# Six groups of squares set around a first tap, one evacuation set ahead of a low part, six turnings moved by one or two places

## The chip, the cores and the metric

The kernel runs on the eight cores of one Trainium2 chip. Every core runs the same program on its own rows, and no core waits for another. The metric is the device time of the slowest core, in microseconds (us). In the names below PE is TensorE (matmuls), PEld its weight loads, DVE VectorE, ACT ScalarE, POOL GpSimd, and SP the engine that issues the DMAs. PSUM is the memory that PE writes; ACT and DVE read it.

## What is computed

One inference step of a decoder trunk: a normalization, one input projection, two groups of heads, an output projection, and a gated feed-forward layer. In the reference the part that matters here is this:

```python
hn = rmsnorm(x, norm1[l])
proj = hn @ w_in[l]
xr, yr, qkv_raw, z, rest = jnp.split(proj, SPLITS[:4], axis=-1)
...
xc, rc_new = causal_conv(xr, rg_conv_s[l], rg_conv_w[l])
...
qkv, gc_new = causal_conv(qkv_raw, gdn_conv_s[l], gdn_conv_w[l])
qkv = jax.nn.silu(qkv.astype(jnp.float32))
q, k, v = jnp.split(qkv, [D_QK, 2 * D_QK], axis=-1)
...
k = l2norm(k.reshape(B, T, GDN_HEADS, GDN_DK))
...
g = -jnp.exp(gdn_A_log[l]) * jax.nn.softplus(a_raw + gdn_dt_bias[l])
```

`causal_conv` is a sum of four shifted copies of its input, each times its own weight (four taps). `l2norm` divides a key by the root of the sum of its squares, so the squares of every key have to be summed. The decays `exp(gc_i - gc_j)` come from running sums of `g`.

## The kernel before, in words

A core holds 1032 columns: 1024 positions of the prompt and 8 new tokens. The input projection has twelve large tiles (`BIG`), each 128 features wide: keys `k0 k1`, recurrent branch `x0`, keys `k2 k3`, `x1`, then values and the rest of `x`. They are units u = 0 to 11, so u = 2 is the first x tile and u = 3 the third key tile.

One large tile on PE is 24 steps: three column groups of 344 columns (n), eight contraction blocks each (f). A step is three matmuls (lines 124 to 126): a weight is split into a high and a low part, and so is the input. The steps of all tiles have one running number, `at = 24*u + 8*n + f`; tile 3 begins at 72, tile 4 at 96. Three tables by that number put other PE work between the steps: `TURN_AT` (turnings of keys, `turn_stat`, line 663), `DECAY_AT` (decay products, `decay`, line 674) and `GRAM_AT`. The gate products of x0 (line 701) are put beside tile 4, from step 97.

What a tile needs from the other engines, each with its own in-order instruction list:

- ACT makes the high part of a weight (`high_part`, line 1003), DVE the low part (`low_part`, line 409).
- When PE is done with a tile, DVE moves it from PSUM into a raw buffer (`evacuate`, lines 1386, 1391, 1392); ACT then makes the first tap (`first_tap`, line 1055 for x, 1058 for keys), DVE the other three (`convolve`, line 1401), and for keys ACT applies silu (line 1062).
- Keys of head h are turned on PE by `turn_stat(k)`, k = 0 to 11, three calls a head: two of four chunks of 128 positions, one of the eight new tokens alone. k = 0, 1, 2 are head 0, k = 3, 4, 5 head 1. The first six use PSUM banks 6 and 7 in turn.
- ACT squares and sums what was turned (`square_keys(k)`, line 1081), and counts `sqk`.

Two waits tie these together. `turn_stat(k)` waits, from k = 2, until `sqk` is k - 1, as it writes the bank that `square_keys(k - 2)` reads. `decay(0)` and `decay(1)` use the same banks and wait for `sqk` 5 and 6; later decays wait for the exponentials on ACT (`exp_decay`, line 1069). Each decay also needs its rows from POOL (`decay_rows`, line 1839), which start once DVE has `g` (line 1512). `first_tap(2)` waits for `evacuate(2)`.

The order of each engine is written out by hand; nothing is scheduled by a planner. On ACT the six groups of squares stand after `first_tap(2)`. On DVE `evacuate(2)` stands after `low_part(4)`, the low part for tile 4.

Of the kernel before, what the change touches and what calls it, by code (L numbers as in the profile page):

```python
# [108 lines left out]
def f32(ap):  # L109
    return ap.bitcast(F32)  # L110
# [18 lines left out]
def build(nc, i, o, scratch):  # L129
# [148 lines left out]

    TURNS = 3 * H
    FIRST_TURNS = 6  # L280
    TURN_AT = {74 + 2 * k: k for k in range(6)} | {122: 6, 124: 7, 126: 8, 141: 9, 143: 10, 145: 11}
    DECAY_AT = {86: 0, 88: 1, 90: 2, 91: 3, 93: 4, 95: 5, 114: 6, 116: 7, 118: 8}
    GRAM_AT = {149 + 4 * c: c for c in range(MT)}
    SUMS_AT = 185
# [47 lines left out]
    def big_bank(u, n):  # L332
        return psum[:, 3 * (u % 2) + n, 0:GROUP]

    def rows_of(m):
        return P if m < NC else LS
# [4 lines left out]
    def chunks_of(k):  # L341

        part = k % 3
        return range(4 * part, min(4 * part + 4, MT))

    def turn_bank(k):

        return 6 + k % 2 if k < FIRST_TURNS else 7 - k % 2
# [50 lines left out]
    def raw_part(eng, u):  # L399

        eng.wait_ge(w_in[u % NA], 16 * (u // NA + 1))
        w_raw, lo, hi = ring[u % NA]
        return w_raw[:, :, :], hi[:, :, :], lo[:, :, :]

    def low_part(eng, u):

        w_raw, w_hi, w_lo = raw_part(eng, u)
        eng.wait_ge(hi_done, u - 1)
        eng.tensor_tensor(w_lo, w_raw, f32(w_hi), ALU.subtract).then_inc(lo_done, 1)  # L409

    def conv_dst(u):
        kind, h = TILES[u]
        return {"k": kk, "v": vv}[kind][:, h, :] if kind != "x" else rb_xc[:, :]

    def taps(u, q):
        return conv_w[:, raw_index(u), q:q + 1]
# [32 lines left out]
    with nc.Block() as block:  # L449
# [118 lines left out]
        def _(eng):  # L568
# [7 lines left out]
            def contract(u, n, f):  # L576

                a, m = GROUPS[n]
                _, lo, hi = ring[u % NA]
                mm = mm3(eng, big_bank(u, n), hi[:, f, :], lo[:, f, :], ht[:, 0, f, a:a + m], ht[:, 1, f, a:a + m],  # L580
                         f == 0, f == KT - 1)
                if f == KT - 1:
                    mm.then_inc(proj, 1)
# [46 lines left out]
            def turn_gates():  # L630
                eng.wait_ge(gt_done, 3)
                for m in range(MT):
                    n = rows_of(m)
                    mm = eng.matmul(psum[0:n, 6, m * 2 * H:(m + 1) * 2 * H], gt[:, toks(m)], sum8[0:4 * H, :],
                                    start=True, stop=True)
                mm.then_inc(gate_proj, 1)
# [14 lines left out]
            def turn_stat(k):  # L651

                h = k // 3
                eng.wait_ge(silu_done, h + 1)
                if k == 0:
                    eng.wait_ge(graw_done, 1)
                elif k in (FIRST_TURNS, FIRST_TURNS + 1):
                    eng.wait_ge(e_exp, NC + k - FIRST_TURNS)
                elif k > 1:
                    eng.wait_ge(sqk, k - 1)  # L660
                for c in chunks_of(k):
                    at = c % 4 * P
                    mm = eng.transpose(psum[0:rows_of(c), turn_bank(k), at:at + P], kk[:, h, key_cols(c)], ident)
                mm.then_inc(ktr, 1)
# [39 lines left out]
            for u in range(2, NBIG):  # L704
                unit_ready(u)
                eng.wait_ge(evac_done, u - 1)
                for n in range(3):
                    for f in range(KT):
                        at = 3 * KT * u + KT * n + f
                        if (u, n, f) == (2, 1, 4):  # L710
                            turn_gates()
                        if at in TURN_AT:
                            turn_stat(TURN_AT[at])
                        if at in DECAY_AT:
# [285 lines left out]
        def _(eng):  # L1000
            def high_part(u):
                w_raw, w_hi, _ = raw_part(eng, u)
                eng.activation(w_hi, w_raw, ACT.Copy).then_inc(hi_done, 1)  # L1003

            def first_high(u, part, sem):

                eng.wait_ge(sem, 16)
                w_raw, _, hi = ring[u]
                eng.activation(hi[:, part, :], w_raw[:, part, :], ACT.Copy).then_inc(first_hi[u], 1)
# [37 lines left out]
            def first_tap(u):  # L1047

                kind, j = TILES[u]
                eng.wait_ge(evac_done, u + 1)  # L1050
                eng.wait_ge(hist_done, u + 1)
                if kind == "x":
                    if j:
                        eng.wait_ge(rg_vec, SCAN * j)
                    eng.activation(conv_dst(u), raw[u % 2][:, 0:WC], ACT.Identity, scale=taps(u, 0),  # L1055
                                   bias=rg_par[:, 0, j:j + 1]).then_inc(tap0, 1)
                else:
                    eng.activation(conv_dst(u), raw[u % 2][:, 0:WC], ACT.Copy, scale=taps(u, 0)).then_inc(tap0, 1)  # L1058

            def silu(u):  # L1060
                eng.wait_ge(conv, 3 * (u + 1))
                eng.activation(conv_dst(u), conv_dst(u), ACT.Silu).then_inc(silu_done, 1)
# [11 lines left out]
            def square_keys(k):  # L1074

                eng.wait_ge(ktr, k + 1)
                if k:
                    eng.wait_ge(sqk, k)
                for c in chunks_of(k):
                    n, h = rows_of(c), k // 3  # L1080
                    ins = eng.activation(junk[0:n, c % 4, :], psum[0:n, turn_bank(k), c % 4 * P:c % 4 * P + P],
                                         ACT.Square, accum_out=ssk[0:n, c, h:h + 1])
                ins.then_inc(sqk, 1)
# [56 lines left out]

            silu(0)
            silu(1)
            high_part(5)
            first_tap(2)
            for k in range(FIRST_TURNS):
                square_keys(k)
            for c in range(6):
                exp_decay(c)

# [198 lines left out]
        def _(eng):  # L1348
# [29 lines left out]
            def evacuate(u):  # L1378

                row = raw[u % 2]  # L1380
                if u >= 2:
                    eng.wait_ge(conv, 3 * (u - 1))
                    eng.wait_ge(state_done, 2 * (u - 1))
                b = 3 * (u % 2)
                eng.wait_ge(proj, 3 * u + 2)
                eng.tensor_tensor(row[:, HIST:HIST + 2 * GROUP].rearrange("p (n m) -> p n m", m=GROUP),
                                  psum[:, b:b + 2, 0:GROUP],
                                  rs_b[:, 0:2 * GROUP].rearrange("p (n m) -> p n m", m=GROUP), ALU.mult)
                a = 2 * GROUP
                eng.wait_ge(proj, 3 * u + 3)  # L1390
                eng.tensor_tensor(row[:, HIST + a:S0], big_bank(u, 2)[:, 0:SEQ - a], rs_b[:, a:SEQ], ALU.mult)
                eng.tensor_tensor(row[:, S0 + HIST:W], big_bank(u, 2)[:, SEQ - a:T - a], rs_b[:, SEQ:T],  # L1392
                                  ALU.mult).then_inc(evac_done, 1)

            def convolve(u, *which):
                eng.wait_ge(tap0, u + 1)
                dst = conv_dst(u)
                for q in which or (1, 2, 3):
                    if q > 1:
                        eng.wait_ge(conv, 3 * u + q - 1)  # L1400
                    eng.scalar_tensor_tensor(out=dst, in0=raw[u % 2][:, q:q + WC], scalar=taps(u, q), in1=dst,  # L1401
                                             op0=ALU.mult, op1=ALU.add).then_inc(conv, 1)
# [112 lines left out]
            eng.tensor_scalar(rg_calc[:, 0:2, :], rg_par[:, 1:3, :], 0.5, None, ALU.mult)  # L1515
            eng.tensor_scalar(rg_calc[:, 2, :], acc[:, MT * H:], 2.0, None, ALU.mult)
            eng.tensor_scalar(rg_calc[:, 3, :], acc[:, MT * H:], -4.0, None, ALU.mult).then_inc(prefix, 1)
            low_part(eng, 4)
            evacuate(2)
            convolve(2)  # L1520
            low_part(eng, 5)
            evacuate(3)
# [515 lines left out]
```

## Time and profile before

| what | value |
|---|---|
| three runs | 456.59, 457.2, 471.67 us, median 457.2 |
| the profiled execution | 456.13 us, span of its slowest core (core 4) 454.3 us |
| spans of the eight cores | 449.3 to 454.3 us |
| PE busy | 418.7 us, 92% of the span |
| DVE, ACT, POOL busy | 235.3, 176.3, 75.4 us |
| chain that ended last | PE 79%, DVE 10%, ACT 4%, issue 3%, DMA 2% |

The profile follows one execution on core 4, the slowest. Its span runs from the first to the last instruction; the rest of the time of the execution lies around the span. In the timeline a row is one instruction or several of one kind in a row; the time in brackets is how long the engine sat idle before it, and what it waited for. "PEclk" is the share of full clock that PE was granted. Its busy tenths in forty slices stand at 9 in most of the span; the granted clock falls in the seventh slice, between 68 and 80 us.

### The profile page before, as it was taken

To read this page: it belongs to the slowest core of one execution; us is meant where nothing else is said; L and a number is where in the kernel's file an instruction comes from. 1 tells how busy PE (TensorE), PEld (TensorE's weight loads), DVE (VectorE), ACT (ScalarE), POOL (GpSimd) and SP (SyncE) were. 2 spreads that over 40 slices of the span, in tenths; PEclk is the share of its full clock that TensorE was granted. 3 is DMA by queue.
4 is the path that set the end of the run, shared out by engine and by line. 5 is a ranking of instruction groups with operands and counts; after the bars stand their busy time and mean duration, and the time that the engine had idled before them with its cause. 6 is when DMAs were issued, how large, how long until landed. Compare 5 with 4: busy or idle time off the path is not lost.

```text
span 454.3 us, 7927 instructions; the slowest of 8 cores (449.3 to 454.3 us)
## 1 busy us (share of the span) xinstructions
PE 418.7 (92%) x3160; PEld 397.3 (87%) x3160; DVE 235.3 (52%) x459; ACT 176.3 (39%) x396; POOL 75.4 (17%) x129
## 2 busy tenths in 40 slices
PE   0999996999999999999988979799999999999993
PEld 0998885788999999999977868699999999999993
DVE  0991587154798499997889645754111111110002
ACT  2960656459614832544363477422300000021110
POOL 0313019100101260001538232310000000000000
PEclk9999996999999999999999999989999999999998
DMA  7852010001102133037900980559998888700001
GB/s 193 263 195 92 1 48 1 13 35 47 48 13 64 52 106 114 28 140 162 351 22 2 320 290 1 183 191 317 299 324 291 290 281 285 276 1 0 1 1 49
DMA packets 29252, 61.23 MB, mean 135 GB/s; under 512 B 12448, under 2 KB 14752, under 8 KB 29216
## 3 DMA queue, kind: packets, MB, share of 16 engines
q1 hardware_dynamic: 29216, 60.73, 41.1%
q8 instruction: 25, 0.41, 0.4%
q14 instruction: 11, 0.09, 0.1%
HBM read 58.53 MB, written 2.19 MB: 134 GB/s over the span
## 4 chain that ended last, share of the span: by engine, by line
PE 79%; DVE 10%; ACT 4%; issue 3%; DMA 2%; POOLq 0%; POOL 0%; DVEq 0%; SPq 0%; ACTq 0%
PE psum L971 18%; PE psum L988 9%; PE psum L124 8%; PE psum L125 8%; PE psum L126 8%; PE psum L742 4%; PE psum L701 3%; PE psum L879 3%; PE psum L800 2%; PE psum L788 2%; DMA xs<-in_x_t 2%; PE psum L748 2%; PE psum L674 2%; PE psum L773 2%; PE psum L686 1%
## 5 line engine op out<-in xcount | busy, mean ns | idle before, releaser
L124 PE MATMUL psum<-ht,w_hi 128*128 128x344 f32 x288 | 102.3, 355 | 12.5 <-DVE w_lo L1353 12.5
L125 PE MATMUL psum<-ht,w_hi 128*128 128x344 f32 x288 | 93.6, 325 | 0.0
L126 PE MATMUL psum<-ht,w_lo 128*128 128x344 f32 x288 | 93.4, 324 | 0.0
L971 PE MATMUL psum<-hfs,plain 128*128 128x136 f32 x704 | 81.9, 279 | 0.0
L971 PEld LDWEIGHTS psum<-hfs,plain 128*128 128x128 f32 x704 | 81.7, 190 | 0.0
L124 PEld LDWEIGHTS psum<-ht,w_hi 128*128 128x128 f32 x288 | 55.6, 193 | 16.0 <-issue 14.4
L125 PEld LDWEIGHTS psum<-ht,w_hi 128*128 128x128 f32 x288 | 55.7, 193 | 3.1 <-issue 1.9
L126 PEld LDWEIGHTS psum<-ht,w_lo 128*128 128x128 f32 x288 | 55.5, 193 | 0.0
L1774 DVE TENSOR_TENSOR gu<-psum,rs_own 128x272 f32<-128x272 f32 x22 | 9.7, 442 | 63.4 <-PE psum L971 63.4
L988 PE MATMUL psum<-hh,plain 128*128 128x136 f32 x352 | 42.1, 279 | 0.0
L988 PEld LDWEIGHTS psum<-hh,plain 128*128 128x128 f32 x352 | 41.4, 190 | 0.0
L1330 ACT ACTIVATE sg<-gu 128x136 f32<-128x136 f32 x22 | 7.0, 317 | 71.8 <-DVE gu L1774 71.8
L1750 DVE TENSOR_TENSOR xo<-xo,psum 128x136 f32<-128x136 f32 x16 | 4.7, 295 | 47.1 <-PE psum L988 39.2
L742 PE MATMUL psum<-xq,plain 128*128 128x140 f32 x192 | 24.4, 284 | 0.0
L742 PEld LDWEIGHTS psum<-xq,plain 128*128 128x128 f32 x192 | 23.4, 190 | 0.0
L1401 DVE SCALAR_TENSOR_TENSOR kk<-raw,conv_w,kk 128x1035 f32<-128x1035 f32 x12 | 15.6, 1297 | 7.4 <-ACT kk L1058 7.2
L1826 POOL COPY states<-raw 128x3 f32<-128x3 f32 x12 | 4.3, 360 | 90.2 <-DVE raw L1392 90.2
L1401 DVE SCALAR_TENSOR_TENSOR rb_xc<-raw,conv_w,rb_xc 128x1035 f32<-128x1035 f32 x12 | 16.4, 1370 | 4.1 <-ACT rb_xc L1055 4.0
L446 POOL TENSOR_TENSOR uu<-cst,d_all 128x512 f32<-128x512 f32 x8 | 10.3, 1288 | 43.9 <-PE psum L773 43.9
L788 PE MATMUL psum<-uu,mp 128*96 128x96 f32 (+2 forms) x192 | 15.7, 225 | 1.9 <-DVE uu L1585 1.5
L788 PEld LDWEIGHTS psum<-uu,mp 128*96 128x96 f32 (+2 forms) x192 | 13.2, 138 | 4.9 <-DVE uu L1585 1.7
L409 DVE TENSOR_TENSOR w_lo<-w_raw,w_hi 128x1024 fp32r<-128x1024 f32 x10 | 13.9, 1389 | 6.1 <-ACT w_hi L1003 6.1
(244 smaller groups left out, 684.1 us busy)
## 6 DMA issues: line engine op xcount, KB each, us to landing
plain<-in_w SPq DMA_DIRECT2D x86, 512.0 KB, 5.4
w_raw<-in_w SPq DMA_DIRECT2D x10, 512.0 KB, 3.3
xs<-in_x_t SPq DMA_DIRECT2D x8, 516.0 KB, 7.8
w_raw<-in_w SPq DMA_DIRECT2D x2, 384.0 KB, 10.1
xo<-in_x_t SPq DMA_DIRECT2D x1, 544.0 KB, 9.9
out_y<-hf SPq DMA_DIRECT2D x2, 272.0 KB, 2.6
rg_w<-in_rg_w SPq DMA_DIRECT2D x1, 512.0 KB, 5.3
scratch_a<-uu SPq DMA_DIRECT2D x32, 16.0 KB
```

The lines of the kernel that those rows point to most:

```text
L124: pe.matmul(out, w_hi, x_hi, start=start, stop=False)
L125: pe.matmul(out, w_hi, x_lo, start=False, stop=False)
L126: return pe.matmul(out, w_lo, x_hi, start=False, stop=stop)
L409: eng.tensor_tensor(w_lo, w_raw, f32(w_hi), ALU.subtract).then_inc(lo_done, 1)
L446: return eng.tensor_tensor(by_block(out), by_block(over(diag, P)), compact[:, t - 1, :, :].unsqueeze(2).to_broadcast([P, H, NB, BL]), ALU. ...
L701: eng.matmul(psum[:, gate_bank(j, n, q), 0:m], rg_w[:, j, q, :], rb_xc[:, a:a + m], start=True, stop=True).then_inc(gate_mm, 1)
L742: mm = eng.matmul(small_bank(u), plain[home(u)][:, f, :], xq[:, f, :], start=f == 0, stop=f == KT - 1)
L788: mm = eng.matmul(psum[0:n, 3, h * P + first:(h + 1) * P], mp[:, h, 0:n], inverse(t)[:, h, first:], start=True, stop=True)
L879: mm = eng.matmul(bank(b, P, NO), plain[home(u)][:, f, :], mixs[f], start=f == 0, stop=f == KT - 1)
L971: mm = eng.matmul(bank(2 * (f % 2) + q, P, NO), plain[home(u)][:, d, :], hfs[:, d, :], start=d == 0, stop=d == KT - 1)
L988: mm = eng.matmul(bank(4 + d % 2, P, NO), plain[home(u)][:, n % KT, :], hh[:, f, :], start=f == 0, stop=f == FT - 1)
L1401: eng.scalar_tensor_tensor(out=dst, in0=raw[u % 2][:, q:q + WC], scalar=taps(u, q), in1=dst, op0=ALU.mult, op1=ALU.add).then_inc(conv, 1)
```

## The change

Three orders change; no instruction is added, taken away or altered.

```diff
-    TURN_AT = {74 + 2 * k: k for k in range(6)} | {122: 6, 124: 7, 126: 8, 141: 9, 143: 10, 145: 11}
+    TURN_AT = {73: 0, 75: 1, 77: 2, 79: 3, 82: 4, 84: 5} | {122: 6, 124: 7, 126: 8, 141: 9, 143: 10, 145: 11}
...
             silu(0)
             silu(1)
+            square_keys(0)
             high_part(5)
+            square_keys(1)
+            square_keys(2)
+            square_keys(3)
             first_tap(2)
-            for k in range(FIRST_TURNS):
-                square_keys(k)
+            square_keys(4)
+            square_keys(5)
             for c in range(6):
                 exp_decay(c)
...
+            evacuate(2)
             low_part(eng, 4)
-            evacuate(2)
             convolve(2)
```

The turnings of heads 0 and 1 stood ahead of steps 74, 76, 78, 80, 82 and 84. The first four now stand ahead of 73, 75, 77 and 79; the last two stay.

On ACT, around the first tap of x0, before (L1062 silu, L1003 high part of tile 5, L1055 first tap, L1081 squares, L1069 exponentials):

```order
L1062 ACTIVATE kk<-kk 128x1035 x2
L1003 ACTIVATE w_hi_97<-w_raw_95 128x1024
L1055 ACTIVATE rb_xc<-raw_111,rg_par,conv_w 128x1035
L1081 ACTIVATE junk,ssk<-psum 128x128 x8
L1081 ACTIVATE junk,ssk<-psum 8x128
L1081 ACTIVATE junk,ssk<-psum 128x128 x8
L1081 ACTIVATE junk,ssk<-psum 8x128
L1069 ACT_TABLE_LOAD
L1069 ACTIVATE uu<-psum 128x512 x6
```

And now:

```order
L1062 ACTIVATE kk<-kk 128x1035 x2
L1081 ACTIVATE junk,ssk<-psum 128x128 x4
L1003 ACTIVATE w_hi_97<-w_raw_95 128x1024
L1081 ACTIVATE junk,ssk<-psum 128x128 x4
L1081 ACTIVATE junk,ssk<-psum 8x128
L1081 ACTIVATE junk,ssk<-psum 128x128 x4
L1055 ACTIVATE rb_xc<-raw_111,rg_par,conv_w 128x1035
L1081 ACTIVATE junk,ssk<-psum 128x128 x4
L1081 ACTIVATE junk,ssk<-psum 8x128
L1069 ACT_TABLE_LOAD
L1069 ACTIVATE uu<-psum 128x512 x6
```

One group of squares now stands ahead of the high part and three more groups ahead of the tap; the last two follow it, and no table load is added.

On DVE, after the steps that make `g`, before (L409 low part of tile 4, L1386 to L1392 the evacuation of tile 2, L1401 the taps of x0):

```order
L1516 TENSOR_SCALAR rg_calc<-sp 128x4
L1517 TENSOR_SCALAR rg_calc<-sp 128x4
L409 TENSOR_TENSOR w_lo_93<-w_raw_92,w_hi_94 128x1024
L1386 TENSOR_TENSOR raw_111<-psum,rs_b 128x688
L1391 TENSOR_TENSOR raw_111<-psum,rs_b 128x336
L1392 TENSOR_TENSOR raw_111<-psum,rs_b 128x8
L1401 SCALAR_TENSOR_TENSOR rb_xc<-raw_111,conv_w,rb_xc 128x1035 x3
```

And now, where the added lines make every line number behind ACT's part four larger:

```order
L1520 TENSOR_SCALAR rg_calc<-sp 128x4
L1521 TENSOR_SCALAR rg_calc<-sp 128x4
L1390 TENSOR_TENSOR raw_111<-psum,rs_b 128x688
L1395 TENSOR_TENSOR raw_111<-psum,rs_b 128x336
L1396 TENSOR_TENSOR raw_111<-psum,rs_b 128x8
L409 TENSOR_TENSOR w_lo_93<-w_raw_92,w_hi_94 128x1024
L1405 SCALAR_TENSOR_TENSOR rb_xc<-raw_111,conv_w,rb_xc 128x1035 x3
```

The three instructions of the evacuation have changed places with the low part.

On PE, at the start of tile 3, the difference (L663 is a turning, L124 to L126 a step):

```order
 L125 MATMUL psum<-ht,w_hi_103 128x344
 L126 MATMUL psum<-ht,w_lo_102 128x344
-L124 MATMUL psum<-ht,w_hi_103 128x344
-L125 MATMUL psum<-ht,w_hi_103 128x344
-L126 MATMUL psum<-ht,w_lo_102 128x344
 L663 MATMUL psum<-cst,kk 128x128 x4
 L124 MATMUL psum<-ht,w_hi_103 128x344
```

The first turning comes one step earlier, and with it the next three; the step that left here stands again between the turnings k = 3 and k = 4. DVE's other rows, POOL's and SP's keep their order.

## Rows read from the trace of the kernel before

**Rows 1.** The page's chain that ended last: share of the span by engine.
```profile
PE 79%; DVE 10%; ACT 4%; issue 3%; DMA 2%; POOLq 0%; POOL 0%; DVEq 0%; SPq 0%; ACTq 0%
```

**Rows 2.** Chain of waits in order of time: start us, us, what.
```profile
66.82 1.98 DVE w_lo L409
...
70.10 1.25 ACT rb_xc L1055
71.35 1.04 ACT junk L1081 x8
```

**Rows 3.** PE's timeline, core 4: start, us, line, operation, count, idle before and releaser.
```profile
64.41 0.60 PE L663 MATMUL psum<-cst,kk 128*128 128x128 f32 x4
...
65.31 0.32 PE L124 MATMUL psum<-ht,w_hi 128*128 128x344 f32 x1
...
65.78 0.60 PE L663 MATMUL psum<-cst,kk 128*128 128x128 f32 x4
...
72.52 0.37 PE L663 MATMUL psum<-cst,kk 128*8 128x128 f32 x1 [5.20 <-ACT junk L1081]
...
78.11 0.27 PE L663 MATMUL psum<-cst,kk 128*8 128x128 f32 x1
...
79.16 1.02 PE L674 MATMUL psum<-uu,cst 128*128 128x512 f32 x2
...
89.52 1.32 PE L701 MATMUL psum<-rb_xc,rg_w 128*128 128x346 f32 x4
```

**Rows 4.** Stretches: us, then PE, PEld, DVE, ACT, POOL busy, clock, DMA share, GB/s.
```profile
67.33:72.52 5.19, 0.00 (x0) 0.03 (x1) 3.87 (x5) 2.33 (x10) 5.19 (x5) 0.71 0.00 0
72.52:76.13 3.61, 3.61 (x15) 3.55 (x15) 3.54 (x3) 2.08 (x15) 3.61 (x5) 0.50 0.02 5
```

**Rows 5.** ACT's timeline, core 4.
```profile
61.62 2.03 ACT L1062 ACTIVATE kk<-kk 128x1035 f32<-128x1035 f32 x2
63.55 1.04 ACT L1003 ACTIVATE w_hi<-w_raw 128x1024 fp32r<-128x1024 f32 x1
...
75.51 0.28 ACT L1081 ACTIVATE junk<-psum 128x128 f32<-128x128 f32 x1 [1.44 <-PE psum L663]
...
76.43 0.22 ACT L1081 ACTIVATION_READ_ACCUMULATOR junk<-psum 128x1 f32 x1
...
78.96 1.28 ACT L1069 ACT_TABLE_LOAD   x1
```

**Rows 6.** DVE's timeline, core 4.
```profile
66.72 2.07 DVE L409 TENSOR_TENSOR w_lo<-w_raw,w_hi 128x1024 fp32r<-128x1024 f32 x1
68.72 0.86 DVE L1386 TENSOR_TENSOR raw<-psum,rs_b 128x688 f32<-128x688 f32 x1
...
71.39 4.87 DVE L1401 SCALAR_TENSOR_TENSOR rb_xc<-raw,conv_w,rb_xc 128x1035 f32<-128x1035 f32 x3 [1.32 <-ACT rb_xc L1055]
...
81.27 0.88 DVE L1386 TENSOR_TENSOR raw<-psum,rs_b 128x688 f32<-128x688 f32 x1 [3.04 <-PE psum L126]
```

**Rows 7.** POOL's timeline, core 4: the rows of decays 0 to 3, then 4 to 7.
```profile
66.67 5.02 POOL L1839 TENSOR_TENSOR uu<-cst,g 128x512 f32<-128x512 f32 x4 [9.89 <-DVE g L1512]
...
74.12 6.01 POOL L1839 TENSOR_TENSOR uu<-cst,g 128x512 f32<-128x512 f32 x4
```

**Rows 8.** A short wait in PE's timeline, core 4.
```profile
128.62 1.16 PE L686 MATMUL psum<-kk 128*128 128x128 f32 x8 [0.56 <-DVE uu L1431]
```

**Rows 9.** The stretch around that wait, columns as in rows 4.
```profile
128.00:152.00 24.00, 23.44 (x162) 21.89 (x162) 19.44 (x46) 7.22 (x10) 1.66 (x4) 1.00 0.17 37
```

**Rows 10.** Spans and mean granted clock of the two slowest cores.
```profile
core 4: 454.3 us, clock 0.986
...
core 6: 453.9 us, clock 0.978
```

**Rows 11.** PE's timeline, core 6: the first turning and the first decay.
```profile
63.03 0.60 PE L663 MATMUL psum<-cst,kk 128*128 128x128 f32 x4
...
77.27 1.02 PE L674 MATMUL psum<-uu,cst 128*128 128x512 f32 x2
```

## The prediction

> **What bounds the kernel now.** I read the chain that ended last first: PE holds 79% of it, DVE 10% and ACT 4% [rows 1]. So the kernel ends sooner only where PE stops waiting, or where the chain has left PE for DVE and ACT. PE's list of waits, read next, has its longest wait after the start at a turning, and the timeline shows it: the turning of the eight new tokens of head 0 (k = 2) starts at 72.52 after 5.20 us of idle, ended by ACT's squares [rows 3]. The chain of waits, read backward from there, tells why ACT was late: DVE's low part for tile 4 from 66.82, the evacuation of tile 2 behind it, ACT's first tap from 70.10, and only then, from 71.35, the squares that PE waits for [rows 2]. The squares did not need the tap; they stood behind it in ACT's list. Their input was there: the turnings k = 0 and 1 had started at 64.41 and 65.78 [rows 3], and ACT, whose high part of 1.04 us began at 63.55 [rows 5], had nothing to do until the tap.
>
> The reader is to see a second cost in the table by stretches: while PE ran nothing the granted clock averaged 0.71, and in the next 3.61 us it was 0.50, the lower level of 1.2 GHz [rows 4]. PE paid for the wait twice.
>
> **What the wait costs in all.** At full clock a full turning and two steps take 65.78 - 64.41 = 1.37 us, a step 65.78 - 65.31 = 0.47 us, and a turning of eight tokens with two steps 79.16 - 78.11 = 1.05 us [rows 3]. Between turning 0 and decay 0 stand four of the first and two of the last: 4 x 1.37 + 2 x 1.05 = 7.58 us. The trace took 79.16 - 64.41 = 14.75 us. The excess is 7.17 us on core 4: 5.20 of idle, 1.8 for half of 3.61 us at half clock, and 0.2 at the seam.
>
> **The moved squares and turnings.** On core 4, with each turning where it now stands:
>
> - Turning 0 comes one step earlier, at 63.94. Its input, head 0 after silu, is ready: both silus together end at 63.65 [rows 5], the first near 62.6. Turning 1 follows at 65.31, turning 2 at 66.68, turning 3 at 67.73.
> - A full turning takes 0.60 [rows 3], so squares 0 can start near 64.55. A group of four squares took 76.43 + 0.22 - 75.51 = 1.14 us [rows 5]; they end at 65.7. Turning 2 wants them by 66.68: no wait.
> - The high part now stands behind them and runs to 66.75 (1.04 [rows 5]). Squares 1 end at 67.9. Turning 3 waits for them; from the end of squares to a turning's start went 72.52 - 72.39 = 0.13 us [rows 2, 3]. It starts at 68.0, a new wait of 0.3 us.
> - The three steps and one turning to turning 4 take 1.37 + 0.47 = 1.84, so it is at 69.9, turning 5 at 71.2 and decay 0 would be at 72.3.
> - On ACT squares 2 (one square) are done before turning 3 is (68.6); squares 3 end at 69.75. The tap takes 1.25 [rows 2] and ends at 71.0, squares 4 at 72.15. Decay 0 wants squares 4: 72.15 + 0.13 = 72.3. PE and ACT meet there, with nothing to spare and nothing lost.
>
> So decay 0 goes from 79.16 to 72.3: 6.9 us earlier. The new wait has its bounds: nothing at the low end (7.2 gained), and 0.3 + 1.25, a whole tap in front of squares that PE waits for, at the high end (5.6 gained). I take 0.3, as it comes from durations of the same instructions. The high part before squares 1 costs no more than this wait; without turnings 0 to 3 moved one step up, it would be smaller still.
>
> **The evacuation ahead of the low part.** Its three instructions took some 1.3 us, from 68.72 until just before the tap at 70.10 [rows 2, 6]. It now starts at 66.72 in place of 68.72 and ends at 68.1, before ACT gets to the tap at 69.75: the tap waits for nothing. Left behind the low part it would have ended near 70.1, and the tap with squares 4 and 5 would have been 0.35 late. The low part, 2.07 us [rows 6], now ends at 70.1; tile 4 on PE needs it near 82, so it costs nothing. Behind it on DVE stand the taps of x0, which wait for ACT's first tap in any case: from 71.0 they take 4.87 [rows 6], to 75.9, where before they ended at 76.26. The gate products need them; those started at 89.52 [rows 3] and come at 82.6. That cover is 6.7 us, and were it gone PE would wait at step 97.
>
> **POOL and SP.** POOL starts its rows of decays when DVE has g, at 66.67, unchanged; a row takes 5.02 / 4 = 1.25 us, later 6.01 / 4 = 1.5 [rows 7]. Row 0 is ready at 67.9, decay 0 comes at 72.3. Row 4 is ready at 74.12 + 1.5 = 75.6; decay 4 stands seven steps and four decays behind decay 0, 72.3 + 7 x 0.47 + 4 x 0.9 = 79.2 (an estimate; a decay's row shows 1.02, and its end lies under the next step [rows 3]). Nothing is moved past a DMA: SP's order stays, and its loads of later weights wait for PE, so they move with it.
>
> **The clock.** The clock fell with PE standing still [rows 4]. A wait of 0.56 us at 128.62 left it at 1.00 over the next 24 us [rows 8, 9]. So I put 0.3 us at no cost in clock. Against this change speaks the Trainium skill, "TensorE: Matmul & The Clock Gate", section "A second HAM failure mode: psum-queue depth-cycling": it tells of a kernel whose PE idled only briefly but often between groups of matmuls, and whose clock went to and fro between its levels. By that rule PE, meeting ACT at turning 3 and again at decay 0, would be at the low level once more, and the sum would be 5.1 in place of 6.9. The row of the 0.56 us wait does not bear it out, though that wait stands alone.
>
> **The sum.** After decay 0 all that PE does waits for PE, or for engines that wait for PE: before, DVE stood idle 3.04 us for PE at the next evacuation [rows 6]. So the 6.9 us should hold to the end: 454.3 - 6.9 = 447.4 on core 4. Core 6, at 453.9 [rows 10], took 77.27 - 63.03 = 14.24 us for the same stretch [rows 11], 6.66 too many; less 0.3, it ends at 447.5. The slowest core so gains 6.8. The profiled execution took 456.13, 1.8 more than its span: 449.3 after. The two runs that lie together, 456.59 and 457.2, are 0.8 above it in the mean, so I forecast **450.0 us** for a middle run. Its own range is 448.5 to 451.5.
>
> **Rivals.**
> - *The clock falls all the same* (8 in 100). The new waits come twice within 5 us. Half of some 3.6 us is lost again: 450.0 + 1.8 = 452. For it: the fall before [rows 4]. Against it: the wait of 0.56 us [rows 8, 9]. "A second HAM failure mode: psum-queue depth-cycling" of the Trainium skill, named above, would have it so.
> - *The wait only moves* (6 in 100), so that the change doesn't do what it says: the squares behind the high part, or the tap ahead of squares 4, hold PE for the high end of the bound, 1.55 instead of 0.3, and the low clock follows: 450.0 + 1.25 + 1.8 = 453. Against it: the rows add up to a wait five times smaller.
> - *DVE becomes the bound* (8 in 100). DVE gains only 0.4 us on the taps of x0 while PE gains 6.9. It then makes the low part for tile 5 to 78.0 and begins the evacuation of tile 3, which PE's second column group now frees near 74.4 (81.27 - 6.9). What was 3.04 us of idle is 3.6 us of delay. PE ends tile 3 near 82.1 and the last piece has to wait for that, so a margin of about 3.2 us is left (82.1 less 78.0 and 0.88). If DVE is later than that, each us goes into tile 4 and its gates; half of the gain gone gives 453.5, all of it 457.
> - *Slower: PE waits for POOL's rows* (2 in 100). Decay 4 stands behind row 4 of POOL, which shares its time with DVE's low part and taps; PE's list stops at that decay, and tiles 3 and 4 are behind it. The margin is 79.2 - 75.6 = 3.6 us. The gain is used up when row 4 comes 10.5 us late, that is, when five rows at 1.25 to 1.5 us take two and a half to three times as long; at four times (some 20 us late) the kernel loses 9.5 and stands at 466. Against it: the low part is beside POOL's rows before and after, and nothing else new meets them.
> - *More than forecast* (4 in 100): over 2% needs 9.1 us, and the whole excess was 7.2 on core 4.
>
> The forecast has the other 72 in 100. About 2%, 9 us, is what a measurement of this kernel can tell from no change; the forecast is 1.5% and so within it. Faster by over 2%: 4 in 100; slower by over 2%: 2 in 100; within: 94. The range reaches from 447.8, the whole excess gained and a run as short as the profiled one, to 453.5, which takes in the clock, the wait that moves, and half of what DVE could take.
>
> **What would show it.** Right: no wait over 1 us at any turning; clock 1.00 from 63 to 90 us; ACT's first tap behind the fourth group of squares, starting near 69.8; decay 0 some 8.4 us after turning 0 on every core; PE's gate products 6.9 us earlier, and every later stage by as much. Wrong: an idle row before turning 3 or decay 0 of over 1 us, a granted clock of 0.50 in that stretch, a decay that waits for POOL, a gate that waits for DVE's taps, or a later stage that is not as much earlier as decay 0.

## The result, and the profile after

The change runs in 450.28 us (median of four runs, 450.18 to 450.79) against 456.89 us for the kernel before (four runs). The ratio is 0.988, with a 95% interval of 0.985 to 0.991: 1.2% faster, within the 2% that one measurement tells from no change, but not zero. The profiled execution took 450.31 us, and its slowest core, now core 3, has a span of 448.5 us; before it was 456.13 and 454.3. (Ratios leave disturbed runs out; so medians and highest times can hold runs that a ratio does not.)

The page of after, its busy times and its chain by engine:

```profile
PE 419.2 (93%) x3160; PEld 397.7 (89%) x3160; DVE 235.7 (53%) x459; ACT 176.6 (39%) x396; POOL 78.0 (17%) x129
...
PE 83%; DVE 8%; ACT 3%; issue 3%; DMA 2%; POOLq 0%; POOL 0%; DVEq 0%; SPq 0%; ACTq 0%
```

PE's busy time is what it was; its share of the chain went from 79% [rows 1] to 83%, and DVE and ACT gave that up. PE's timeline of after on core 4 (start, us, line, operation, count, and in brackets the idle before) shows where:

```profile
62.72 0.60 PE L663 MATMUL psum<-cst,kk 128*128 128x128 f32 x4
...
65.48 0.27 PE L663 MATMUL psum<-cst,kk 128*8 128x128 f32 x1
...
66.61 0.63 PE L663 MATMUL psum<-cst,kk 128*128 128x128 f32 x4
...
70.93 1.02 PE L674 MATMUL psum<-uu,cst 128*128 128x512 f32 x2
...
81.28 1.32 PE L701 MATMUL psum<-rb_xc,rg_w 128*128 128x346 f32 x4
```

The turning of the eight new tokens, which had 5.20 us of idle before it [rows 3], follows its step at 65.48 with nothing in brackets. From turning 0 to decay 0 it is 70.93 - 62.72 = 8.21 us where [rows 3] give 14.75. The first gate product stands 81.28 - 70.93 = 10.35 us behind decay 0, as before (89.52 - 79.16 = 10.36): what was gained at decay 0 is still whole there. The table by stretches (us, then PE, PEld, DVE, ACT and POOL busy, granted clock, DMA share, GB/s), core 4:

```profile
63.00:70.00 7.00, 7.00 (x51) 6.66 (x50) 4.38 (x12) 6.20 (x33) 6.04 (x8) 1.00 0.23 78
70.00:81.50 11.50, 11.50 (x54) 8.60 (x53) 8.61 (x7) 5.82 (x14) 7.50 (x5) 1.00 0.00 0
```

PE is busy throughout and its clock stays at 1.00, the level of 2.4 GHz, where it stood at 0.71 and 0.50 [rows 4]. ACT on the same core:

```profile
63.35 0.28 ACT L1081 ACTIVATE junk<-psum 128x128 f32<-128x128 f32 x1 [2.43 <-PE psum L663]
...
64.37 1.07 ACT L1003 ACTIVATE w_hi<-w_raw 128x1024 fp32r<-128x1024 f32 x1
...
68.29 1.27 ACT L1055 ACTIVATE rb_xc<-raw,rg_par,conv_w 128x1035 f32<-128x1035 f32 x1
...
71.06 1.28 ACT L1069 ACT_TABLE_LOAD   x1
```

The wait has changed sides: ACT now sits 2.43 us for PE's first turning, and the tap comes behind four groups of squares.

A table over all cores says more than core 4 alone. "Stretch" is from the start of tile 3 to decay 0, "rest" from decay 0 to the core's last instruction, both in us and read from the traces:

| core | stretch before | after | rest before | after |
|---|---|---|---|---|
| 0 | 16.55 | 8.75 | 376.4 | 376.7 |
| 1 | 13.86 | 8.69 | 375.2 | 376.1 |
| 2 | 13.66 | 8.71 | 375.1 | 376.0 |
| 3 | 13.88 | 8.70 | 375.2 | 376.7 |
| 4 | 15.74 | 8.68 | 375.2 | 375.9 |
| 5 | 13.83 | 8.70 | 375.2 | 377.0 |
| 6 | 15.18 | 8.73 | 376.6 | 374.3 |
| 7 | 13.95 | 8.69 | 375.1 | 375.9 |

The stretch is 8.7 us everywhere: 5.0 to 7.8 us were won, 5.9 in the mean. The rest got longer on seven cores, by 0.3 to 1.8 us. The first column has two kinds of core: on cores 0 and 4 PE waited 5.2 us at the turning, on the six others 3.7, since PE came there some 1.5 us later: its clock had already fallen once near 55 us, in tile 2. (From a short wait of PE for ACT, 0.37 us long and at 43 to 47 us on every core, to tile 3 it takes 16.05 us on cores 0 and 4 and 17.6 on the six others.) Core 6 waited 3.7 us too, but its clock stayed low for longer. The time to the start of tile 3, 60.4 to 63.5 us before and 59.2 to 63.2 after, differs from core to core by more than the rest does; no run here looks into the part ahead of that wait.

On five of the seven the lengthening begins near 262 us. PE's two longest waits of after, core 3 (us in total, times, longest):

```profile
PE psum L124 <- DVE w_lo L1357: 11.4, 1, 11.4
PE psum L748 <- ACT uu L1211: 2.7, 1, 2.7
```

The first is the start of the kernel. The second, where PE turns values and ACT (behind an exponential and its table load) has not copied out their bank, was there before on every core with the same length. The timeline at it, core 3 of after, and then the table by stretches around it:

```profile
264.88 1.01 PE L748 MATMUL psum<-cst,vv 128*8 128x128 f32 x4 [2.66 <-ACT uu L1211]
```

```profile
262.00:269.00 7.00, 4.34 (x28) 3.66 (x27) 1.92 (x6) 5.63 (x17) 1.37 (x1) 0.76 0.38 135
```

And core 3 of the kernel before:

```profile
270.46 0.60 PE L748 MATMUL psum<-cst,vv 128*8 128x128 f32 x4 [2.66 <-ACT uu L1207]
```

```profile
269.00:276.00 7.00, 5.54 (x53) 4.91 (x54) 2.64 (x9) 5.66 (x22) 0.34 (x1) 1.00 0.22 89
```

The wait is the same 2.66 us. Before, the clock stayed at 1.00 behind it and four turnings took 0.60; after, it was 0.76 in the mean of the stretch and they took 1.01. Followed by landmarks, core 3 is 5.55 us ahead up to there and 4.06 behind it: 1.5 us are gone. Cores 0, 4, 5 and 7 lose 1.3 to 1.5 us at the same place, cores 1 and 2 0.9 us near 225 us; core 6, whose clock fell there before and no longer does, wins 1.5. Core 0 first wins 1.0 near 232 us, where its clock fell before.

Over all cores the rest goes with the number of falls of the granted clock to 0.50 between decay 0 and 440 us. With one fall it is 375.1 to 375.2 (six cores of before) and 374.3 (core 6 of after); with two it is 376.4 and 376.6 (cores 0 and 6 of before) and 375.9 to 377.0 (seven cores of after). PE's idle time behind decay 0 did not grow: 11.0 to 11.4 us in sum before, 10.6 to 11.4 after. So the clock, not a wait, took part of the gain back.

### The profile page after: what moved, and what is told of

It reads as the page before. It is cut to its first block, busy times and chain, and to the rows that moved or that the text cites. A ratio compares the mean times of both kernels' runs of the same rounds, so it can differ in the third digit from the quotient of the medians.

```text
span 448.5 us, 7927 instructions; the slowest of 8 cores (444.6 to 448.5 us)
## 1 busy us (share of the span) xinstructions
PE 419.2 (93%) x3160; PEld 397.7 (89%) x3160; DVE 235.7 (53%) x459; ACT 176.6 (39%) x396; POOL 78.0 (17%) x129
## 4 chain that ended last, share of the span: by engine, by line
PE 83%; DVE 8%; ACT 3%; issue 3%; DMA 2%; POOLq 0%; POOL 0%; DVEq 0%; SPq 0%; ACTq 0%
PE psum L971 18%; PE psum L124 9%; PE psum L988 9%; PE psum L125 9%; PE psum L126 9%; PE psum L742 4%; PE psum L701 3%; PE psum L879 3%; PE psum L800 2%; PE psum L788 2%; PE psum L748 2%; DMA xs<-in_x_t 2%; PE psum L674 2%; PE psum L773 2%; PE psum L686 1%
## 5 line engine op out<-in xcount | busy, mean ns | idle before, releaser
L124 PE MATMUL psum<-ht,w_hi 128*128 128x344 f32 x288 | 101.8, 354 | 11.4 <-DVE w_lo L1357 11.4
L126 PE MATMUL psum<-ht,w_lo 128*128 128x344 f32 x288 | 93.4, 324 | 0.0
L124 PEld LDWEIGHTS psum<-ht,w_hi 128*128 128x128 f32 x288 | 55.5, 193 | 14.9 <-issue 13.3
L126 PEld LDWEIGHTS psum<-ht,w_lo 128*128 128x128 f32 x288 | 55.4, 192 | 0.0
L1405 DVE SCALAR_TENSOR_TENSOR rb_xc<-raw,conv_w,rb_xc 128x1035 f32<-128x1035 f32 x12 | 17.4, 1450 | 5.3 <-ACT rb_xc L1055 5.2
L701 PE MATMUL psum<-rb_xc,rg_w 128*128 128x346 f32 (+1 forms) x48 | 17.0, 457 | 0.0
```

The costliest lines, as they stand in the source:

```text
L124: pe.matmul(out, w_hi, x_hi, start=start, stop=False)
L126: return pe.matmul(out, w_lo, x_hi, start=False, stop=stop)
L701: eng.matmul(psum[:, gate_bank(j, n, q), 0:m], rg_w[:, j, q, :], rb_xc[:, a:a + m], start=True, stop=True).then_inc(gate_mm, 1)
```

## The experiments

**Which of the three edits carries it.** Four kernels, each compared with the kernel before. First, ACT's order alone, with PE's and DVE's as before:

```diff
             silu(1)
+            square_keys(0)
             high_part(5)
+            square_keys(1)
+            square_keys(2)
+            square_keys(3)
             first_tap(2)
-            for k in range(FIRST_TURNS):
-                square_keys(k)
+            square_keys(4)
+            square_keys(5)
```

> The kernel before with ACT's new order alone: the squares around the first tap, the evacuation and the turnings as before. Theory (the wait of 5.2 us stood in ACT's list, the squares behind the tap): the wait at turning 2 goes, a wait of 0.3 us comes at turning 3, and decay 0 follows turning 0 by some 8.4 us in place of 14.75 on core 4; some 6 us faster than before at the slowest core's decay 0, 450.5 to 452 us. Rival (DVE's low part ahead of the evacuation is the cause, as the chain of waits begins there): the squares alone gain little, turning 2 still waits 3 us or more, 455 us or later.

Measured: 450.31 us, ratio 0.986 (0.981 to 0.992), 0.2 us under the range expected. PE's and ACT's timelines, core 4:

```profile
67.48 0.27 PE L663 MATMUL psum<-cst,kk 128*8 128x128 f32 x1
...
72.75 1.10 PE L674 MATMUL psum<-uu,cst 128*128 128x512 f32 x2
```

```profile
70.31 1.27 ACT L1055 ACTIVATE rb_xc<-raw,rg_par,conv_w 128x1035 f32<-128x1035 f32 x1
```

No idle before the turning, decay 0 9.0 to 9.1 us behind tile 3's start on all cores. This edit alone brings the gain: the time is that of the whole change. The moved turnings take another 0.3 us off the stretch (it is 8.7 with them, in the fourth kernel below too), too little for the time to show.

Second, the evacuation alone:

```diff
-            low_part(eng, 4)
             evacuate(2)
+            low_part(eng, 4)
             convolve(2)
```

> The kernel before with DVE's new order alone: evacuation 2 ahead of the low part. Theory: the tap and the squares behind it come some 2 us earlier, so the wait at turning 2 falls from 5.2 to 3.3 us on cores like core 4 and from 3.7 to 1.8 on the others; 2 us faster, up to 3.6 where the clock no longer falls: 453 to 455 us. Rival (the evacuation carries the gain): the wait at turning 2 goes, 450 to 451 us.

Measured: 454.2 us, ratio 0.994 (0.991 to 0.997). PE's timeline on core 0, then the stretch:

```profile
68.15 0.37 PE L663 MATMUL psum<-cst,kk 128*8 128x128 f32 x1 [3.21 <-ACT junk L1081]
...
75.66 1.02 PE L674 MATMUL psum<-uu,cst 128*128 128x512 f32 x2
```

```profile
68.00:75.00 7.00, 6.85 (x30) 6.68 (x31) 5.79 (x4) 3.86 (x28) 7.00 (x7) 0.58 0.01 2
```

With the low part out of ACT's way the tap comes 2 us sooner, and so do the squares behind it: a wait of 3.21 on core 0, 1.72 on core 4. Part of the chain of [rows 2] was cut, but squares behind a tap still hold PE. The clock still falls there on five cores (0, 3, 4, 6, 7). On cores 1, 2 and 5 it does not, though they wait 1.7 us like core 4, and their stretch is 10.7 us where core 4 has 12.25. Core 1:

```profile
68.00:75.00 7.00, 6.98 (x41) 5.68 (x41) 5.45 (x5) 5.24 (x25) 7.00 (x7) 1.00 0.00 0
```

Third, the turnings alone:

```diff
-    TURN_AT = {74 + 2 * k: k for k in range(6)} | {122: 6, 124: 7, 126: 8, 141: 9, 143: 10, 145: 11}
+    TURN_AT = {73: 0, 75: 1, 77: 2, 79: 3, 82: 4, 84: 5} | {122: 6, 124: 7, 126: 8, 141: 9, 143: 10, 145: 11}
```

> The kernel before with the turnings moved alone. Theory: turning 2 still waits for the squares until the same moment, which now stands one step earlier in PE's list, so one step more is left behind the wait, and some of it at the low clock: decay 0 is 0.5 to 0.9 us later than before, 457 to 458 us, or no change within the measurement. Rival (the turnings came too late for the squares): 1 us faster or more, 456 us or less.

Measured: 456.47 us, ratio 0.999 (0.996 to 1.002). PE, core 4:

```profile
69.98 0.37 PE L663 MATMUL psum<-cst,kk 128*8 128x128 f32 x1 [4.17 <-ACT junk L1081]
...
76.58 1.02 PE L674 MATMUL psum<-uu,cst 128*128 128x512 f32 x2
```

A turning that PE reaches half a microsecond sooner waits half a microsecond longer (4.17 where such a core had 3.7). Alone, this edit does nothing.

Fourth, the change without its evacuation:

```diff
-            evacuate(2)
             low_part(eng, 4)
+            evacuate(2)
```

> The changed kernel with the evacuation put back behind the low part; squares and turnings as changed. Theory: on cores where DVE's steps for g end late against PE the first tap is 0.35 us later, and decay 0 by at most that; elsewhere nothing. 450 to 451 us, no difference that can be measured. Rival (the evacuation is needed for the gain): a wait of 1 us or more at decay 0 or turning 5, 452 us or later.

Measured: 450.63 us, ratio 0.986 (0.982 to 0.991). PE's and ACT's timelines, core 4:

```profile
62.10 0.60 PE L663 MATMUL psum<-cst,kk 128*128 128x128 f32 x4
...
70.31 1.02 PE L674 MATMUL psum<-uu,cst 128*128 128x512 f32 x2
```

```profile
67.68 1.27 ACT L1055 ACTIVATE rb_xc<-raw,rg_par,conv_w 128x1035 f32<-128x1035 f32 x1
```

Again 70.31 - 62.10 = 8.21 us, and 8.68 to 8.70 for the stretch on all cores. Beside the squares' new order the evacuation is worth nothing. In this execution every core was of the kind whose clock falls in tile 2, where DVE is early against PE; the other kind was not seen with this edit.

**Where part of the gain went.** The theory to be tested: the wait of 2.66 us near 262 us brings the clock down at some moments and not at others. The rival: something else in the later stages costs it. The first attempt takes ACT's exponential (`gate_decay(3, 0)`, with the table load) from in front of the copy that PE waits for:

```diff
                 key_tail(t + 1)
-                if t == 5:
-                    gate_decay(3, 0)
...
                 if t == 5:
                     scale_values(0)
+                    gate_decay(3, 0)
```

> The changed kernel with one more order changed on ACT: in the fifth chunk of the recurrence the two long steps of the last recurrent branch (tanh, table load, exponential, 3.8 us) go behind the four short steps that PE waits for. Theory (the same cure works at PE's next longest wait, 2.66 us at the turning of the new tokens' values, and the low clock after 262 us follows that wait): the wait goes, and with it the low clock there; but the ACT step of the next chunk now stands behind the 3.8 us and holds PE for part of it: 1 to 1.5 us from the wait and up to 1.5 from the clock, 447.5 to 449.5 us. Rival (the wait only moves, and the clock falls with it): 450 to 451 us.

Measured: 449.7 us, ratio 0.989 (0.985 to 0.993). PE and ACT, core 3:

```profile
266.17 0.64 PE L788 MATMUL psum<-uu,mp 128*32 128x32 f32 x8 [2.69 <-ACT uu L1234]
```

```profile
262.06 1.23 ACT L1102 ACTIVATE rb_t<-rb_r,rg_calc 128x1035 f32<-128x1035 f32 x1
...
265.76 0.36 ACT L1234 ACTIVATE uu<-psum 64x256 f32<-64x256 f32 x1
```

The exponential went behind one copy and in front of the next, and PE waits 2.69 us for that one; the clock falls behind it. The wait moved and the theory's number missed. It does not tell the two apart.

The second shifts the moment and leaves the wait: eleven useless products, 11 x 0.157 = 1.73 us of PE, ahead of tile 5.

```diff
+    EXTRA = 11
...
+                        if at == 24 * 5:
+                            _, _, hi = ring[u % NA]
+                            for _ in range(EXTRA):
+                                eng.matmul(big_bank(u, n), hi[:, f, :], ht[:, 0, f, 0:GROUP], start=True, stop=True)
```

> The changed kernel with eleven matmuls of no use ahead of tile 5 on PE, whose output the tile overwrites: 11 x 0.157 = 1.7 us, with which everything behind moves. Theory (whether the clock falls after the wait of 2.66 us near 262 us depends on the moment at which PE comes to it, not on the change): other cores, or none, show 0.50 there; from decay 0 to the end it takes 1.7 us more than in the changed kernel where the fall stays, and about 0.2 more where it is gone; 450.5 to 452 us. Rival (the new order brings the fall about): the same cores as in the changed kernel show it, 452 us.

Measured: 450.71 us, ratio 0.988 (0.986 to 0.991): 1.73 us of added work, and the time of the change. Core 0, the wait in the timeline and the stretch around it, then both for core 4 (line numbers here are five larger):

```profile
263.60 0.60 PE L753 MATMUL psum<-cst,vv 128*8 128x128 f32 x4 [2.66 <-ACT uu L1216]
```

```profile
262.00:269.00 7.00, 5.40 (x52) 4.79 (x53) 2.50 (x9) 5.65 (x22) 0.30 (x2) 1.00 0.02 7
```

```profile
265.30 1.01 PE L753 MATMUL psum<-cst,vv 128*8 128x128 f32 x4 [2.66 <-ACT uu L1216]
```

```profile
262.00:269.00 7.00, 4.34 (x31) 3.67 (x30) 2.16 (x6) 5.95 (x17) 1.79 (x1) 0.76 0.57 229
```

One kernel, one wait of one length, two cores: 1.00 and 0.76. Five cores (0, 2, 3, 5, 7) had no fall between 220 and 440 us but one near 287; on those the rest is 376.0 to 376.1, that is 374.3 without the added work, the value of core 6 of after. Core 4's rest is 377.4, 1.3 us above core 0's. So the same wait goes with a fall on one core and with none on another.

The third fills the wait with three useless products of 128x512 on a bank that nobody reads then:

```diff
                 if t == 5:
+                    for _ in range(3):
+                        eng.matmul(bank(7), ident, vv[:, 0, 0:BANK], start=True, stop=True)
                     turn_values(0)
```

> The changed kernel with three products of no use, 128x512, some 2.6 us in all, in PE's wait of 2.66 us at the turning of the new tokens' values near 262 us. The wait is as long, but PE does not stand still. Theory (the clock falls there because PE stands still): clock 1.00 from 255 to 275 us on every core, the stretch from decay 0 to the end 1.5 us shorter on the cores where it fell, 448.5 to 449.5 us. Rival (the fall has another cause, such as the small matmuls around it): 0.50 stays, 450 to 451 us.

Measured: 448.55 us, ratio 0.984 (0.982 to 0.987). Core 3, timeline and stretch:

```profile
259.16 2.77 PE L923 MATMUL psum<-vv,cst 128*128 128x512 f32 x6
261.99 0.60 PE L748 MATMUL psum<-cst,vv 128*8 128x128 f32 x4
```

```profile
262.00:269.00 7.00, 7.00 (x65) 6.08 (x66) 3.63 (x13) 5.64 (x18) 1.82 (x2) 1.00 0.04 14
```

ACT's copy comes when it came, the turnings start behind the useless products, and the clock holds: no core fell between 255 and 275 us, and the rest is 373.5 to 375.3 on seven cores. The clock still fell near 285 us on cores 1, 3 and 4, and near 225 and 287 us on core 2, whose rest is 376.4. The fourth adds one such product in each of three shorter waits, near 223, 284 and 285 us:

```diff
+                if t == 2:
+                    eng.matmul(bank(6), ident, vv[:, 0, 0:BANK], start=True, stop=True)
...
+                if t == 7:
+                    eng.matmul(bank(4), ident, kk[:, 0, 0:BANK], start=True, stop=True)
                 substitute(t + 1, 1)
...
                 if t == 7:
+                    eng.matmul(bank(4), ident, kk[:, 0, 0:BANK], start=True, stop=True)
                     key_query(0)
```

> The kernel with the three products of no use in the wait near 262 us, and three more, 128x512 and 0.86 us each, in the waits of 1.4, 1.5 and 0.95 us before, near 223, 284 and 285 us, which are as long or longer. Theory (the clock falls there because PE stands still): the stretches at 0.50 near 225 and 286 us go on more cores, and with them 0.9 to 1.5 us on the slowest core: 446.5 to 448 us. Rival (what is left comes from the small matmuls of the recurrence): 448 to 449 us, and the falls stay.

Measured: 448.3 us, ratio 0.983 (0.981 to 0.986), spans 442.8 to 446.7. The time lies 0.3 above the theory's range and in the rival's; the falls went as the theory had it, on all cores but core 2, which fell once near 291 us. Core 3 from 220 to 438 us:

```profile
220.00:300.00 80.00, 76.11 (x644) 64.96 (x643) 55.33 (x124) 42.03 (x128) 28.95 (x47) 1.00 0.44 149
300.00:438.00 138.00, 137.99 (x1192) 137.97 (x1193) 22.55 (x70) 19.41 (x56) 0.00 (x0) 1.00 0.59 193
```

And the first of these stretches in after, core 3:

```profile
220.00:300.00 80.00, 71.42 (x613) 63.94 (x613) 53.49 (x121) 41.52 (x126) 26.71 (x45) 0.96 0.43 146
```

Beside it ran the kernel of e8 once more, with the three products near 262 us alone:

> The kernel with the three products near 262 us once more, beside the last one on the same chip, so that the two are compared in one set: 448 to 449 us.

Measured: 450.52 us, ratio 0.989 (0.987 to 0.992). That missed. Nothing fell at 262 us, but the clock fell near 285 us on cores 0, 1 and 6, and near 225 and 287 us on core 2; core 0:

```profile
284.00:293.00 9.00, 7.18 (x52) 6.98 (x53) 5.24 (x20) 0.65 (x2) 2.18 (x6) 0.62 0.63 213
```

The rest is 376.2 to 376.6 on those four and 373.5 to 374.3 on the others (core 4 fell near 292 us). The falls near 285 to 296 us are no new ones: every core of after has one there. Filling one wait alone thus leaves falls at the waits around it, on some cores and in some executions, and on three cores of this one the clock stayed low twice as long as in after; e8's 448.55 was one of two outcomes.

For e9 the question was asked twice more. The first repeat:

> The kernel with products of no use in four waits once more, beside the one in which the gates' turnings come in three pieces: 448 to 448.5 us as in its first set, where one such kernel's second set came out 2 us above its first.

The set gives no ratio. Its profiled execution took 449.32 us, above the 448 to 448.5 expected, with falls at 292 to 295 us on cores 0, 2 and 7. The second:

> The kernel of e9 once more, for the number that e12 could not give. Theory (filling PE's waits near 223, 262 and 285 us with useless products keeps the clock up on nearly every core): the slowest core again near 446 to 447 us of span, from the first decay to the end 373.5 to 374.5 us on at least six cores, the time 448 to 449 us, ratio to the kernel before 0.981 to 0.986. Rival (e9 was one lucky set): falls of the clock between 220 and 300 us on the slowest core, 450 to 451 us, ratio 0.987 to 0.990 like the change itself.

Measured: ratio 0.984 (0.979 to 0.989). Four of the five runs in the ratio took 447.86 to 448.59 us, the fifth 451.13. In its profile no core's clock falls between 60 and 438 us, and the rest is 373.5 to 373.7 on all eight. Core 3:

```profile
220.00:300.00 80.00, 76.26 (x644) 65.15 (x644) 55.32 (x124) 42.09 (x129) 29.20 (x47) 1.00 0.47 157
```

So e9 is faster than the kernel before, and in the medians some 2 us faster than the change (448.3 against 450.28). The second is likely and not shown by the times: the two were measured in different sets, and the ratios' intervals overlap (0.981 to 0.986 and 0.979 to 0.989 for the two sets of e9, 0.985 to 0.991 for the change). The traces carry it: with no fall behind decay 0 the rest is 373.5 to 373.8, with two, in after, it is 375.9 to 377.0.

**The fall in tile 2.** The last run takes e9 and splits the 18 small gate turnings (2.07 us in a row) into three pieces between steps, since the clock falls behind them on most cores:

```diff
-            def turn_gates():
+            def turn_gates(part):
...
-                for m in range(MT):
+                for m in range(3 * part, 3 * part + 3):
...
-                        if (u, n, f) == (2, 1, 4):
-                            turn_gates()
+                        if (u, n) == (2, 1) and 4 <= f < 7:
+                            turn_gates(f - 4)
```

> The kernel with products of no use in four waits, and the eighteen small turnings of the gates in tile 2, some 2.1 us in one piece after which the clock falls to 0.50 on most cores near 55 us, in three pieces with a step between them. Theory (that piece is what the clock falls after, and the fall is what sets the two kinds of core apart): no core shows 0.50 between 53 and 60 us, tile 3 starts 1.5 us earlier on the cores that had it; 446 to 447.5 us. Rival (the fall has another cause, such as the narrow gate products before): it stays, 448 to 449 us.

Measured: 448.62 us, ratio 0.982 (0.979 to 0.985), no better than e9. Cores 1 and 2, the stretch behind them:

```profile
56.00:63.00 7.00, 7.00 (x28) 6.94 (x29) 6.03 (x11) 5.51 (x9) 0.00 (x0) 0.51 0.00 1
```

```profile
56.00:63.00 7.00, 6.25 (x41) 5.97 (x40) 6.65 (x14) 6.03 (x15) 0.00 (x0) 1.00 0.23 67
```

The fall is gone on five cores and stays on three (core 1's is the longest). The expectation, no core and 446 to 447.5 us, missed. What makes it fall there is open. Why the five cores gained nothing stands in the rows of core 0, DVE then PE:

```profile
57.43 0.23 DVE L1494 TENSOR_TENSOR graw<-psum,rs_tok 128x64 f32<-128x64 f32 x1 [2.74 <-PE psum L634]
...
61.74 1.22 DVE L409 TENSOR_TENSOR w_lo<-w_raw,w_hi 128x1024 fp32r<-128x1024 f32 x1
```

```profile
63.06 0.40 PE L124 MATMUL psum<-ht,w_hi 128*128 128x344 f32 x1 [0.76 <-issue]
```

DVE waits 2.74 us for the last piece of the turnings (1.22 on core 1 of e9), its taps and the low part for tile 3 come later by that, and PE, which waits for that low part before tile 3, starts the tile right behind its end (61.74 + 1.22 = 62.96), though PE's own row names no releaser. From PE's 0.37 us wait near 45 us to tile 3 it takes 17.54 us on these five cores: as long as with the fall and the turnings in one piece (17.6), and 1.5 us longer than without the fall (16.05, cores 1 and 2 of e9). The split cost what the fall had cost.

## Why the prediction was right, and where it missed

- **What bounds the kernel.** Right. ACT's squares behind the tap held PE, and e1 shows that their order alone brings the gain; e2 shows that the low part and the evacuation of [rows 2] were the next links, worth about 2 us while the squares stand behind them.
- **The stretch.** Forecast for core 4: decay 0 6.9 us earlier. Measured against tile 3's start: 15.74 - 8.68 = 7.06. Core 6: 6.36 forecast, 6.45 measured. The new wait at turning 3 was put at 0.3; turning 3 came 66.61 - 65.48 = 1.13 us behind turning 2 where a full-speed pair takes 1.05, so it is 0.1 at most and no row has it. PE and ACT meet at decay 0 with next to nothing lost: from turning 0 it took 8.21 us where full speed, 7.58 and the step of 0.47 that moved in, is 8.05. The aside that without the moved turnings the wait "would be smaller still" was wrong: in e1 the same way took 72.75 - 64.73 = 8.02 us for 7.58 at full speed, so 0.44 was lost there and 0.16 here.
- **The two cores that were read.** Cores 4 and 6 were the slowest, and held a large excess. The other cores but core 0 gained 5.0 to 5.3 us in the stretch. Core 3, slowest after, is one of them: from 452.6 it won 5.2 there and 0.4 ahead of tile 3, gave back 1.5 in the rest, and ended at 448.5. As a size of the effect, 5.9 in the mean is fairer than 6.9.
- **The evacuation at no cost, and 0.35 us without it.** No cost, yes. The 0.35 was not seen in e4, whose cores were all of the kind that leaves DVE more time; for the kind of core 4 before it stays an estimate.
- **DVE and POOL.** The rows of after, core 4, DVE then POOL:

```profile
65.28 1.80 DVE L409 TENSOR_TENSOR w_lo<-w_raw,w_hi 128x1024 fp32r<-128x1024 f32 x1
69.59 5.83 DVE L1405 SCALAR_TENSOR_TENSOR rb_xc<-raw,conv_w,rb_xc 128x1035 f32<-128x1035 f32 x3 [2.52 <-ACT rb_xc L1055]
...
77.33 0.86 DVE L1390 TENSOR_TENSOR raw<-psum,rs_b 128x688 f32<-128x688 f32 x1
81.01 0.51 DVE L1395 TENSOR_TENSOR raw<-psum,rs_b 128x336 f32<-128x336 f32 x1 [2.82 <-PE psum L126]
```

```profile
69.31 7.01 POOL L1843 TENSOR_TENSOR uu<-cst,g 128x512 f32<-128x512 f32 x4
```

  The low part took 1.80 and not 2.07, the taps 5.83 and not 4.87, and POOL's later rows (7.01 and not 6.01 [rows 7]) now lie beside them from start to end. The taps end at 75.4, 5.9 us ahead of the gate products at 81.28: the cover that was counted at 6.7 held. DVE's rival came as far as its margin and no further. DVE no longer idles for PE at the first piece of tile 3's evacuation (77.33, where before it waited 3.04 us [rows 6]). It still idles 2.82 us for PE at the second piece, where the forecast left about 3.2. No decay waited for POOL: PE was busy from 70.00 to 81.50 throughout.
- **The clock.** At 63 to 81.5 us it stayed at 1.00, as forecast. The Trainium skill, "TensorE: Matmul & The Clock Gate", section "A second HAM failure mode: psum-queue depth-cycling", which was weighed against the change, speaks of short idles between groups of matmuls. Here PE had none left to speak of, so the place did not try it. Between 220 and 300 us, where PE waits 2.66 us once and 0.8 to 1.5 us several times, the trace agrees with it in part: the granted clock was 0.96 on core 3 with the waits and 1.00 with most of them filled, but core 6 of after, with the same waits, fell once where core 3 fell twice.
- **The step that failed: "the 6.9 us should hold to the end".** It was argued from engines alone: all that PE does afterwards waits for PE. That is true of the waits, which have their old lengths, and not of the clock around them. Seven cores gave back 0.3 to 1.8 us. On the profiled execution the forecast was 449.3 and it took 450.31; the forecast for a middle run added 0.7, by which the profiled execution of before was short, and after it was the middle run. So that 450.0 lies near 450.28 is partly luck: a gain put 1.0 too high and a surcharge of 0.7 that was not needed.
- **The range.** Its lower end, 447.8, does not come out of its two terms, "the whole excess gained and a run as short as the profiled one": 456.13 less 7.2 is 448.9.

Shown: the order of the squares makes the gain; the loss downstream is PE at the lower clock around waits that had not changed; filling the wait near 262 us kept the clock up there on every core of e8, e10 and e9. Open: what decides the moment and the core, since cores with the same waits in the same execution differ.

## What to carry to other kernels

An engine's in-order list is read for what stands ahead of the instruction that another engine waits for: here a tap whose result reached PE only 18 us later, at the gates, held squares whose first input had been there for over 6 us. A gain in one stage is carried to the end by the work but not by the clock, so PE's waits downstream (here of 0.8 to 2.66 us) are places where part of it can be lost, and the bound of such a loss, 0.9 to 1.5 us each here, belongs in the range. Useless products in those waits are a cheap trial, all of them at once: one filled wait alone left falls at the others.

## What was not expected of the hardware

- The same wait of 2.66 us left the granted clock at 1.00 on one core and at 0.76 over the next stretch of 7 us on another, in one execution of one kernel (e6), at a cost of 1.3 us of the rest. A wait of 1.7 us did the same in e2: 1.00 over the next 7 us on core 1, a fall on core 4.
- PE busy with hardly a break from 300 to 438 us kept a granted clock of 1.00 on core 3 of e9, and to 437 us on every core of it.
- DVE's taps and POOL's rows take longer side by side: three taps 5.83 us and four rows 7.01 us where they lie so throughout, against 4.87 and 6.01 [rows 6, 7] where they did so in part. Three taps of keys of the same shape took 3.96 us where POOL ran nothing (core 1 of e9, from 55.04).
